# Four moves of instructions in a two-layer decoder step on eight cores: scale factors, own keys, scan fills, one exponential

## The chip, the cores and the metric

The kernel runs on the 8 cores of one Trainium2 chip, each with its own TensorE (PE in the profile, its weight loads PEld), VectorE (DVE), ScalarE (ACT), GpSimd (POOL) and SyncE (SP). The time is that of the slowest core, in microseconds (us), as a median of several executions.

## The reference

A prompt of 1024 tokens and eight samples of 4 tokens each pass through the same two layers. Layer 0 mixes by RWKV-7 and an S5 state space model, layer 1 by differential attention:

```
def rmsnorm(x, g):
    y = xf * lax.rsqrt(jnp.mean(xf * xf, axis=-1, keepdims=True) + RMS_EPS)
    return (y * g.astype(F32)).astype(x.dtype)
...
    cond = jax.nn.silu(c)
    for layer in range(DEPTH):
        mod = cond @ W['w_ada'][layer] + W['b_ada'][layer]
        sh_m, sc_m, g_m, sh_f, sc_f, g_f = jnp.split(mod[:, None, :], 6, axis=-1)
        h = rmsnorm(x, W['norm_mix'][layer]) * (1.0 + sc_m) + sh_m
        if layer % 2 == 0:
            y, shift1, wkv1, sre1, sim1 = rwkv_s5_mixer(h, shift0, wkv0, sre0, sim0, W)
        else:
            y, k_rows, v_rows = diff_attn_mixer(h, lam, attend, W)
        x = x + g_m * (y @ W['w_out'][layer])
        h = rmsnorm(x, W['norm_mlp'][layer]) * (1.0 + sc_f) + sh_f
        x = x + g_f * (jnp.square(jax.nn.relu(h @ W['w_up'][layer])) @ W['w_down'][layer])
```

The RWKV part goes through the tokens by a recurrence on a 64x64 state per head; its inputs r, k, v are one projection `z = h @ w_in_ab`, each token mixed with the one before. Attention makes two score matrices per head, one softmax each, and subtracts the second, scaled, from the first.

## The kernel before

Activations lie with features on the 128 partitions and tokens in the columns: x, h and the mixer's output are 8 tiles of 1028 columns (1024 prompt tokens and the core's 4 sample tokens). Layer 0 and the keys and values of layer 1 are computed on every core for the whole prompt; from the attention on, a core has only its own 128 query tokens. Five engine programs are written out by hand, each a fixed order; they meet only by semaphores. `when(step)` names a step of another engine, and the names of the steps behind an instruction are what it signals. Each engine waits for its own last instruction too, so VectorE and ScalarE go strictly one after the other.

The stages, with the times of the profile:

- **Modulation and first norm** (26 to 84 us). TensorE makes the rows of the conditioning product, `modulation`; ScalarE copies each (`mod_copied`) and, after a turn on TensorE, adds the bias (`mod_biased`). Between them ScalarE makes the mean square's inverse root (`std`). VectorE multiplies the 8 tiles by it (`first_norm`, `h_scaled`), `gains` makes the scale factors `(1 + scale) * norm weight`, and ScalarE applies them and the shift to each tile (`h_ready`), for which it waits for `gain`. TensorE's first z tile takes the tiles of h one by one as they become ready.
- **The scan** (148 to 738 us). The recurrence is cut into tiles of 128 tokens for a pair of heads, 8 tiles for each of 4 pairs. A tile goes through 13 stages of small matmuls (64x64) with copies between; a *slot* is one step of this pipeline, in which a tile and the one 7 stages ahead each do a stage, 56 slots per pair. Beside the stages a slot can hold: `prep` (decays, key norm and the like for the next half pair), `post` (group norm and gate of the half pair before), `few` (the samples), and **fills**, by which TensorE uses its free time: two matmuls per slot of the next pair's r, k, v projection (z, in 9 chunks), of its decay inputs (lwa), and the rows of the modulation of later norms ("ada" and "turn"). `PLAN` fixes the slot of each fill. TensorE issues the fills of slot s at the end of slot s; ScalarE and VectorE empty the bank one slot later (`late`). For a z chunk ScalarE scales the bank (`z_scaled`) and VectorE adds the shifted product (`z_mixed`), and only then the bank is free again. The fills use banks 6 and 7 in turn. On ScalarE, prep and post are: a square and a scaling (prep 0), two exponentials (prep 1), a logarithm (prep 3) and an exponential (prep 4), a square, a logarithm and an exponential (post). Logarithm, exponential and sigmoid each need their table loaded.
- **S5, output, MLP of layer 0** (738 to 1850 us), which the change leaves alone.
- **Keys** (1850 to 1948 us). 8 tiles of the key projection, in three matmuls of split operands each; ScalarE copies each tile into `kT`. VectorE then picks the core's own 128 key tokens by a sum over the 8 cores' blocks, each times a 0 or 1 of `core` (`own_rows`, `own_columns`): `kown`, which TensorE turns for the output p_k.
- **Values and attention** (1948 to 2159 us). `SIDE` lists for each of 32 units of the value projection what goes beside it: turns of cache pages ("turn"), their scores ("score"), and for the prompt's heads "scores", "exp" (ScalarE, two exponentials over 1024 keys), "probs" (VectorE), "pt" (turned probabilities), "o" (the head's output, copied by ScalarE). TensorE, VectorE and ScalarE all read this list and do their parts in its order.
- **The core's own tokens** (2159 to 2338 us).

In the profile nearly all instructions of TensorE have line L976, ScalarE's L2873 (activation) and L2876 (copy), VectorE's L1931 (two tensors), L1934 (scalar), L1937 (scalar and tensor), L1940 (copy): those of helpers. `h_buffer` holds h, `banks` is PSUM, `work` holds the scan's Z, XY and powers of the triangular inverse, `mix_buffer` its turned factors and masked grams (in the attention: kT and pages), `x_buffer` prep's and post's rows (in the attention: value rows, pages' turned copies, kown).

Of the kernel before, what the change touches and what calls it, by code (L numbers as in the profile page):

```python
# [32 lines left out]
KT = D // P  # L33
CORES = 8
# [138 lines left out]
def weight_stream(w):  # L173
# [37 lines left out]
             "mod_sums mod_copied mod_turned mod_biased ident_made",  # L211
    "norm": "squares ssq sq_added std h_ready h_scaled h_hi y_hi y_split x_part h_few",
    "split": "w_hi w_split split_used hid_sq hid_hi v_hi v_split v_used",
    "tile": "x_tile set_done set_part set_free relu hidden mixed weights_used z_scaled z_ready z_used z_copied",
    "mix_in": "lora_ready sg_ready lw_ready lwa_done lwa_made s0_in sout_out rwkv_done vecs_made",
    "prep": "prep_lc prep_sq prep_am e_l rk_ready kk_sum kk_clamped kk_norm bonus_sum bon prep_done",
    "post": "mean_sum centered qo_sq var_sum var_read gn_std gate_sum mix_half",
# [20 lines left out]
class Ledger:  # L238
# [22 lines left out]
    def when(self, *step):  # L261

        if self.known is None:
            return self.sem("first_build"), 1
        name, value = self.known[step]
        return self.sem(name), value
# [34 lines left out]
def smp(ap):  # L301
# [46 lines left out]
    5: (("turn", 0), ("exp", 1), ("probs", 1),),  # L348
    6: (("turn", 1), ("score", 0),),
    7: (("turn", 2), ("score", 1), ("scores", 2), ("pt", 1),),  # L350
    8: (("turn", 3), ("score", 2), ("o", 0), ("exp", 2), ("probs", 2),),
    9: (("turn", 4), ("score", 3), ("o", 1),),
    10: (("turn", 5), ("score", 4), ("pt", 2),),
    11: (("turn", 6), ("score", 5), ("scores", 3),),
# [1562 lines left out]
def vector_program(nc, block, led, m):  # L1917
# [5 lines left out]
    def _(ve):  # L1923
# [6 lines left out]
        def tt(out, x, y, op, *steps):  # L1930
            do(v.tensor_tensor(out, x, y, op), *steps)  # L1931
# [73 lines left out]
        def gains(layer, w):  # L2005

            sc, r = (SC_M, SC_F)[w], VEC[("norm_mix", "norm_mlp")[w]][0] + 8 * layer
            g = m.gain[:, layer, w, :, :]
            ts(g, m.modT[:, layer, sc:sc + 8, :], 1.0, ALU.add)
            tt(g, g, rep(m.vecT[:, r:r + 8], ND), ALU.mult, ("gain", layer, w))  # L2010

        def first_norm():

            next_set()
            ve.wait_ge(*when("std", (0, 0)))
            for k in range(KT):
                tt(m.hT[:, k, :], m.xT[:, k, :], m.rstd, ALU.mult, ("h_scaled", 0, 0, k))

        def split_norm(layer, w):
# [46 lines left out]
        r = VEC["rwkv_mu"][0]  # L2066
        ts(m.keep[:, :], m.vecT[:, r:r + ZT], -1.0, ALU.mult, 1.0, ALU.add, steps=[("keep",)])
        first_norm()
        ve.wait_ge(*when("mod_biased", ADA_FIRST - 1))
        gains(0, 0)  # L2070


        ve.wait_ge(*when("spilled", 0))
# [192 lines left out]

        ve.wait_ge(*when("key_minus_row"))
        ts(m.cmask, m.cmask, m.core[:, 0:1], ALU.is_gt, NEG, ALU.mult)
        ve.wait_ge(*when("kT_ready"))
        own_columns(m.kown, m.kT, ("k_own",))  # L2270

        def split_values(i, c):

# [585 lines left out]
def scalar_program(nc, block, led, m, a):  # L2859
# [4 lines left out]
    def _(ac):  # L2864
# [10 lines left out]
        def cp(out, x, *steps):  # L2875
            do(nc.scalar.copy(out, x), *steps)  # L2876
# [210 lines left out]
        for s, old, new, prep, post, step in slots():  # L3087
            for tile in (old, new):
                if tile:
                    scalar_rwkv_stage(ac, led, m, act, cp, *tile)  # L3090
            if prep:
                scalar_rwkv_prep(ac, led, m, act, *prep)
            if post:
                scalar_rwkv_post(ac, led, m, act, *post)
            if step is not None:
                scalar_few(ac, led, m, act, step)
            fill(late)
            late = PLAN.get(s, ())
            if post and post[0] == N_HALF - 1 and post[1] in U_COPY_IN_POST:
                u_copy(U_COPY_IN_POST[post[1]])  # L3100
                if post[1] == "exp":
                    ac.wait_ge(*when("s5_rows_in"))
                    act(c["DT"], c["LOGDT"], ACT.Exp, ("dt_exp",))
# [184 lines left out]
        for i in range(8):  # L3288
            n, s = next_set()
            ac.wait_ge(*when("set_done", n))  # L3290
            two = m.kT[:, i, 0:2 * CH].rearrange("p (c t) -> p c t", c=2)
            cp(two, banks[:, s:s + 2, 0:CH])
            cp(m.kT[:, i, 2 * CH:T], banks[:, s + 2, 0:T - 2 * CH], ("set_free", n), *([("kT_ready",)] if i == 7 else []))
            if i % 2:
                split_weights(AT_QKV + i // 2 + 2)

# [261 lines left out]
```

## Time and profile before

| | |
|---|---|
| median of 3 runs | 2360.28 us (2354.19 to 2361.72) |
| the profiled execution's own time | 2340.18 us |
| its span, slowest core (7) | 2338.2 us |
| spans of the other cores | 2323.7 to 2332.2 us |
| mean granted TensorE clock, core 7 | 0.957 of 2.4 GHz |
| TensorE matmul busy | 92% of the span |
| VectorE, ScalarE busy | 51%, 30% |
| chain that ended last | PE 72%, DVE 13%, issue 8%, ACT 5% |

A busy share is the time in which the engine had an instruction at work; matmuls are pipelined, so TensorE at 92% need not be at its peak. The chain is followed back from the last instruction, at each step to what released it. The clock is what TensorE was granted: 1 is 2.4 GHz, 0.5 is 1.2 GHz, and a value between is a mean over a stretch with both.

### The profile page before, as it was taken

The numbers are of one execution on the slowest core, as the hardware profiler recorded it, in microseconds if no ns is written. First come the engines' busy times: TensorE is split into PE (matmuls) and PEld (weight loads), VectorE is DVE, ScalarE is ACT, GpSimd is POOL, SyncE is SP. The second block draws the span as 40 slices with busy tenths as digits, with TensorE's granted clock in tenths as the row PEclk, the third lists the DMA queues.
The fourth block names the chain that finished last, engine by engine and source line by source line (L and its number), as shares of the span: only waits on it lengthen the run. The fifth ranks groups of instructions, "written<-read, shape, count | busy, mean of one in ns | idle before, by whom it ended". The sixth has DMA issues, their size and how long they took to land.

```text
span 2338.2 us, 45854 instructions; the slowest of 8 cores (2323.7 to 2338.2 us)
## 1 busy us (share of the span) xinstructions
PE 2142.9 (92%) x19695; PEld 1861.7 (80%) x19695; DVE 1182.1 (51%) x2249; ACT 704.7 (30%) x1297; POOL 73.5 (3%) x133
## 2 busy tenths in 40 slices
PE   6899899898888987799999999999999999999887
PEld 4556666666566876598999999999999898778887
DVE  4236655566644977435644554455445853442412
ACT  5434443454434223313211111111121422342100
POOL 1000000000000200000000000000000000111000
PEclk8899999999878989899999999999999999999998
DMA  9210301204222220030111111111111023325685
GB/s 297 77 37 21 108 13 53 86 20 129 95 94 81 65 91 20 19 118 28 54 55 37 37 55 55 37 37 55 55 37 45 28 73 103 97 91 172 200 241 155
DMA packets 150381, 185.11 MB, mean 79 GB/s; under 512 B 4494, under 2 KB 139061, under 8 KB 149924
## 3 DMA queue, kind: packets, MB, share of 16 engines
q1 hardware_dynamic: 142712, 162.06, 22.0%
q0 software_dynamic: 6576, 19.48, 2.8%
q8 instruction: 156, 2.56, 0.4%
q10 hardware_dynamic: 892, 0.65, 0.1%
q14 instruction: 45, 0.37, 0.0%
HBM read 176.02 MB, written 6.14 MB: 78 GB/s over the span
## 4 chain that ended last, share of the span: by engine, by line
PE 72%; DVE 13%; issue 8%; ACT 5%; ACTq 1%; DMA 0%; POOL 0%; DVEq 0%; POOLq 0%
PE banks L976 69%; DVE x_buffer L1937 3%; PE banks L980 3%; DVE work L1931 2%; DVE mix_buffer L1931 2%; DVE w_lo L1931 2%; ACT work L2873 1%; DVE work L1937 1%; ACT L2873 1%; ACT x_buffer L2873 1%; DVE h_buffer L1937 1%; DVE h_buffer L1931 1%; ACTq L2886 1%; ACT mix_buffer L2876 0%; DVE work L1940 0%
## 5 line engine op out<-in xcount | busy, mean ns | idle before, releaser
L1937 DVE SCALAR_TENSOR_TENSOR x_buffer<-banks,modT,x_buffer 128x684 f32<-128x684 f32 (+2 forms) x408 | 234.4, 575 | 136.2 <-PE banks L976 124.7
L1931 DVE TENSOR_TENSOR work<-work 128x64 f32<-128x64 f32 (+7 forms) x210 | 113.1, 539 | 311.4 <-ACT work L2873 305.7
L976 PE MATMUL banks<-h_hi,w_hi 128*128 128x342 f32 (+1 forms) x1152 | 246.5, 322 | 8.5 <-DVE h_lo L1937 5.6
L976 PE MATMUL banks<-h_hi,w_lo 128*128 128x342 f32 (+1 forms) x1152 | 245.7, 321 | 0.0
L976 PE MATMUL banks<-h_lo,w_hi 128*128 128x342 f32 (+1 forms) x1152 | 245.7, 321 | 0.0
L976 PE MATMUL banks<-h_buffer,weight_ring 128*128 128x342 f32 (+1 forms) x672 | 229.3, 475 | 13.8 <-ACT h_buffer L2873 9.8
L976 PEld LDWEIGHTS banks<-h_hi,w_hi 128*128 128x128 f32 x1152 | 194.2, 189 | 12.3 <-issue 8.5
L2873 ACT ACTIVATE work<-banks 128x256 f32<-128x256 f32 (+5 forms) x134 | 65.8, 491 | 442.0 <-PE banks L976 438.8
L976 PEld LDWEIGHTS banks<-h_hi,w_lo 128*128 128x128 f32 x1152 | 194.9, 189 | 0.0
L976 PEld LDWEIGHTS banks<-h_lo,w_hi 128*128 128x128 f32 x1152 | 194.6, 189 | 0.0
L976 PEld LDWEIGHTS banks<-h_buffer,weight_ring 128*128 128x128 f32 x672 | 121.8, 194 | 77.3 <-issue 27.4
L976 PE MATMUL banks<-work 64*64 64x64 f32 (+5 forms) x3262 | 171.8, 256 | 12.5 <-DVE work L1931 4.4
L976 PEld LDWEIGHTS banks<-work 64*64 64x64 f32 (+3 forms) x3262 | 126.2, 137 | 57.6 <-issue 27.8
L976 PE MATMUL banks<-hidden_hi,w_hi 128*128 128x342 f32 (+1 forms) x768 | 164.6, 322 | 6.8 <-DVE x_buffer L1937 6.8
L976 PE MATMUL banks<-work,weight_ring 128*128 128x132 f32 x1280 | 154.3, 286 | 16.7 <-DMA weight_ring<-in_w_up 7.4
L2876 ACT CAST w_hi<-weight_ring 128x2048 fp32r<-128x2048 f32 (+1 forms) x56 | 86.3, 1541 | 271.6 <-PE banks L976 269.2
L976 PEld LDWEIGHTS banks<-work,weight_ring 128*128 128x128 f32 x1280 | 153.3, 199 | 17.7 <-issue 8.1
L976 PE MATMUL banks<-hidden_lo,w_hi 128*128 128x342 f32 (+1 forms) x768 | 163.6, 321 | 0.0
L976 PE MATMUL banks<-hidden_hi,w_lo 128*128 128x342 f32 (+1 forms) x768 | 162.8, 320 | 0.0
L976 PEld LDWEIGHTS banks<-hidden_hi,w_hi 128*128 128x128 f32 x768 | 128.1, 189 | 11.4 <-DVE x_buffer L1937 11.3
L976 PEld LDWEIGHTS banks<-hidden_hi,w_lo 128*128 128x128 f32 x768 | 130.4, 189 | 0.0
L976 PEld LDWEIGHTS banks<-hidden_lo,w_hi 128*128 128x128 f32 x768 | 129.5, 188 | 0.0
(315 smaller groups left out, 3134.8 us busy)
## 6 DMA issues: line engine op xcount, KB each, us to landing
weight_ring<-in_w_ada SPq DMA_DIRECT2D x48, 1024.0 KB, 5.5
weight_ring<-in_w_up SPq DMA_DIRECT2D x32, 1024.0 KB, 5.4
weight_ring<-in_w_down SPq DMA_DIRECT2D x32, 1024.0 KB, 5.1
weight_ring<-in_diff_w_qkv SPq DMA_DIRECT2D x12, 1024.0 KB, 5.7
weight_ring<-in_w_out SPq DMA_DIRECT2D x8, 1024.0 KB, 6.7
weight_ring<-in_w_in_ab SPq DMA_DIRECT2D x12, 512.0 KB, 5.9
x_spill<-x_buffer SPq DMA_DIRECT2D x1, 4112.0 KB, 24.7
x_buffer<-x_spill SPq DMA_DIRECT2D x1, 4112.0 KB, 13.8
```

The lines of the kernel that those rows point to most:

```text
L976: return nc.tensor.matmul(out, lhsT, rhs, start=start, stop=stop)
L980: return nc.tensor.transpose(out, in_, m.ident[0:k, 0:k])
L1931: do(v.tensor_tensor(out, x, y, op), *steps)
L1937: do(v.scalar_tensor_tensor(out=out, in0=x, scalar=s, in1=y, op0=o1, op1=o2), *steps)
L2873: do(nc.scalar.activation(out, x, f, bias=bias, scale=scale, **kw), *steps)
L2876: do(nc.scalar.copy(out, x), *steps)
L2886: ac.dma_start(dst, src).then_inc(*sig("actdma", step, by=16))
```

## The change

Four edits, each a move of instructions within an engine's program.

1. First norm: VectorE makes the scale factors (`gains(0, 0)`, with its wait for the last bias) between the second and the third of the eight multiplies, no longer after them.
2. Own keys: VectorE picks them tile by tile, each behind ScalarE's copy of that tile (a new step `kT_part`), no longer all in one after the last copy.
3. Scan: in each slot ScalarE does the fills directly behind the stages, ahead of prep, post and few.
4. Unit 8 of `SIDE`: "exp" and "probs" of head 2 stand ahead of "o" of head 0.

```
-    8: (("turn", 3), ("score", 2), ("o", 0), ("exp", 2), ("probs", 2),),
+    8: (("turn", 3), ("score", 2), ("exp", 2), ("probs", 2), ("o", 0),),
...
             ve.wait_ge(*when("std", (0, 0)))
             for k in range(KT):
+                if k == 2:
+                    ve.wait_ge(*when("mod_biased", ADA_FIRST - 1))
+                    gains(0, 0)
                 tt(m.hT[:, k, :], m.xT[:, k, :], m.rstd, ALU.mult, ("h_scaled", 0, 0, k))
...
         first_norm()
-        ve.wait_ge(*when("mod_biased", ADA_FIRST - 1))
-        gains(0, 0)
...
-        ve.wait_ge(*when("kT_ready"))
-        own_columns(m.kown, m.kT, ("k_own",))
+        for i in range(KT):
+            ve.wait_ge(*when("kT_part", i))
+            cp(m.kown[:, i, OWN:TO], m.kT[:, i, TP:T])
+            own_rows(m.kown[:, i, 0:OWN], lambda c: m.kT[:, i, c * OWN:c * OWN + OWN], CORES, *([("k_own",)] if i == KT - 1 else []))
...
                     scalar_rwkv_stage(ac, led, m, act, cp, *tile)
+            fill(late)
+            late = PLAN.get(s, ())
             if prep:
                 scalar_rwkv_prep(ac, led, m, act, *prep)
             if post:
                 scalar_rwkv_post(ac, led, m, act, *post)
             if step is not None:
                 scalar_few(ac, led, m, act, step)
-            fill(late)
-            late = PLAN.get(s, ())
```

TensorE's order is the same in both. VectorE in the first norm, before and now (`work` is the inverse root, `x_buffer` x):

```order
-L1931 TENSOR_TENSOR h_buffer<-x_buffer,work 128x1028 x8
+L1931 TENSOR_TENSOR h_buffer<-x_buffer,work 128x1028 x2
 L1934 TENSOR_SCALAR gain<-modT 128x16
 L1931 TENSOR_TENSOR gain<-gain,vecT 128x16
+L1931 TENSOR_TENSOR h_buffer<-x_buffer,work 128x1028 x6
```

The two instructions on the gain now stand behind two multiplies instead of eight. Next ScalarE in the scan, at a place with modulation rows (first pair's end; `x_buffer` is prep's and post's rows: first two logarithms, then two exponentials), before:

```order
L2876 COPY mix_buffer<-banks 128x128
L2873 ACT_TABLE_LOAD
L2873 ACTIVATE x_buffer<-x_buffer 128x512 x2
L2873 ACT_TABLE_LOAD
L2873 ACTIVATE x_buffer<-x_buffer,eps 128x512
L2873 ACTIVATE x_buffer<-x_buffer 128x512
L2873 ACTIVATE modT<-banks,bT 128x2 x2
L2876 COPY modulation_rows<-banks 128x256
L2876 COPY mix_buffer<-banks 128x128
L2876 COPY work<-banks 128x128
```

and now:

```order
L2879 COPY mix_buffer<-banks 128x128
L2876 ACT_TABLE_LOAD
L2876 ACTIVATE x_buffer<-x_buffer 128x512 x2
L2876 ACTIVATE modT<-banks,bT 128x2 x2
L2879 COPY modulation_rows<-banks 128x256
L2876 ACT_TABLE_LOAD
L2876 ACTIVATE x_buffer<-x_buffer,eps 128x512
L2876 ACTIVATE x_buffer<-x_buffer 128x512
L2879 COPY mix_buffer<-banks 128x128
L2879 COPY work<-banks 128x128
```

The bias and the row's copy moved ahead of the second table load and the two exponentials. The same at a place with a z chunk (second pair; `chunk_edges` and `one_minus_mu` are the chunk's two instructions), before:

```order
L2876 COPY mix_buffer<-mix_buffer 128x2x64
L2876 COPY mix_buffer<-banks 128x128
L2873 ACT_TABLE_LOAD
L2873 ACTIVATE x_buffer<-x_buffer 128x512 x2
L2876 COPY chunk_edges<-banks 128x1
L2873 ACTIVATE work<-banks,one_minus_mu 128x342
L2873 ACT_TABLE_LOAD
L2873 ACTIVATE x_buffer<-x_buffer,eps 128x512
```

and now:

```order
L2879 COPY mix_buffer<-mix_buffer 128x2x64
L2879 COPY mix_buffer<-banks 128x128
L2879 COPY chunk_edges<-banks 128x1
L2876 ACTIVATE work<-banks,one_minus_mu 128x342
L2876 ACT_TABLE_LOAD
L2876 ACTIVATE x_buffer<-x_buffer 128x512 x2
L2876 ACT_TABLE_LOAD
L2876 ACTIVATE x_buffer<-x_buffer,eps 128x512
```

The chunk's two instructions moved ahead of the logarithms and their table. Over the whole scan ScalarE has two table loads fewer, 55 for 57 in the program; nothing else is added or taken away there.

## Rows read from the trace of the kernel before

**Rows 1.** Waits of TensorE, 148 to 640 us: total us, times, longest.

```profile
PE banks L976 <- DVE work L1937: 9.2, 9, 4.0
PE banks L976 <- ACT modulation_rows L2876: 8.8, 9, 2.5
```

**Rows 2.** Timeline, first norm: start us, us, engine, instruction, count [idle before <- releaser].

```profile
53.54 10.07 DVE L1931 TENSOR_TENSOR h_buffer<-x_buffer,work 128x1028 f32<-128x1028 f32 x8 [8.33 <-ACT work L2873]
56.22 0.56 ACT L2873 ACTIVATE modT<-banks,bT 128x2 f32<-128x2 f32 x2 [0.64 <-PE banks L976]
...
64.11 2.94 ACT L2873 ACTIVATE h_buffer<-h_buffer,modT,gain 128x1024 f32<-128x1024 f32 x3 [7.34 <-DVE gain L1931]
65.92 0.91 PE L976 MATMUL banks<-h_buffer,weight_ring 128*128 128x342 f32 x1 [9.80 <-ACT h_buffer L2873]
```

**Rows 3.** Stretches: us, busy PE PEld DVE ACT POOL, clock, DMA share, GB/s.

```profile
276.21:281.58 5.37, 5.37 (x50) 3.25 (x51) 2.85 (x6) 1.18 (x4) 0.00 (x0) 0.68 0.36 98
420.76:427.44 6.68, 6.68 (x51) 4.12 (x51) 2.83 (x6) 1.62 (x5) 0.00 (x0) 0.53 0.44 127
...
714.73:720.73 6.00, 6.00 (x47) 3.26 (x47) 1.74 (x4) 1.38 (x4) 0.00 (x0) 0.51 0.50 163
2017.64:2021.05 3.41, 3.41 (x17) 3.41 (x17) 0.58 (x1) 0.00 (x0) 0.00 (x0) 0.50 0.00 0
...
65.92:72.00 6.08, 6.08 (x11) 3.72 (x12) 1.20 (x8) 5.88 (x7) 0.00 (x0) 0.50 0.67 194
```

**Rows 4.** Timeline, picks of own keys and of the root's columns (1886).

```profile
1886.59 2.68 DVE L1937 SCALAR_TENSOR_TENSOR work<-work,core_sb 128x128 f32<-128x128 f32 x7
...
1948.52 0.18 DVE L1940 COPY x_buffer<-mix_buffer 128x32 f32<-128x32 f32 x1 [40.48 <-ACT mix_buffer L2876]
...
1949.53 9.21 DVE L1937 SCALAR_TENSOR_TENSOR x_buffer<-mix_buffer,core_sb,x_buffer 128x1024 f32<-128x1024 f32 x7
...
1960.97 2.57 ACT L2876 CAST w_hi<-weight_ring 128x512 fp32r<-128x512 f32 x4 [0.93 <-DMA weight_ring<-in_diff_w_qkv]
```

**Rows 5.** Timeline, scan, a place with modulation rows.

```profile
271.18 1.29 ACT L2873 ACTIVATE x_buffer<-x_buffer 128x512 f32<-128x512 f32 x2
...
272.49 1.28 ACT L2873 ACT_TABLE_LOAD   x1
...
275.79 0.37 ACT L2876 COPY modulation_rows<-banks 128x256 f32<-128x256 f32 x1
...
276.21 0.61 PE L976 MATMUL banks<-strip_pick,modulation_rows 128*128 128x2 f32 x4 [2.42 <-ACT modulation_rows L2876]
...
277.10 0.69 DVE L1931 TENSOR_TENSOR x_buffer<-banks,work 128x512 f32<-128x512 f32 x1
```

**Rows 6.** Timeline, scan, a place with a z chunk.

```profile
343.82 0.55 ACT L2873 ACTIVATE work<-banks,one_minus_mu 128x342 f32<-128x342 f32 x1
...
344.47 0.57 DVE L1937 SCALAR_TENSOR_TENSOR work<-banks,vecT,work 128x341 f32<-128x341 f32 x1 [2.27 <-ACT work L2873]
...
345.42 0.33 PE L976 MATMUL banks<-msk,mix_buffer 64*64 64x64 f32 x4 [1.49 <-DVE mix_buffer L1931]
...
347.10 0.27 ACT L2876 COPY mix_buffer<-banks 128x128 f32<-128x128 f32 x1
```

**Rows 7.** Timeline, attention, units 8 and 9.

```profile
2006.90 0.59 ACT L2876 COPY x_buffer<-banks 128x512 f32<-128x512 f32 x1 [0.40 <-PE banks L980]
...
2010.99 0.27 ACT L2876 COPY work<-banks 128x128 f32<-128x128 f32 x1 [3.50 <-PE banks L976]
2011.39 1.11 ACT L2873 ACTIVATE weight_ring<-banks,work 128x1024 f32<-128x1024 f32 x1
...
2014.31 0.17 DVE L2819 RECIPROCAL work<-work 128x2 f32<-128x2 f32 x1 [6.26 <-ACT x_buffer L2876]
...
2016.81 0.69 DVE L1940 COPY x_buffer<-banks 128x512 f32<-128x512 f32 x1
...
2017.64 3.65 PE L976 MATMUL banks<-weight_ring,x_buffer 128*128 128x128 f32 x16 [3.54 <-DVE x_buffer L1940]
```

More of the change, by code:

```diff
@@ L213 @@
     "split": "w_hi w_split split_used hid_sq hid_hi v_hi v_split v_used",
-    "tile": "x_tile set_done set_part set_free relu hidden mixed weights_used z_scaled z_ready z_used z_copied",
+    "tile": "kT_part kT_ready x_tile set_done set_part set_free relu hidden mixed weights_used z_scaled z_ready z_used z_copied",
     "mix_in": "lora_ready sg_ready lw_ready lwa_done lwa_made s0_in sout_out rwkv_done vecs_made",
@@ L3292, in _ @@
             cp(two, banks[:, s:s + 2, 0:CH])
-            cp(m.kT[:, i, 2 * CH:T], banks[:, s + 2, 0:T - 2 * CH], ("set_free", n), *([("kT_ready",)] if i == 7 else []))
+            cp(m.kT[:, i, 2 * CH:T], banks[:, s + 2, 0:T - 2 * CH], ("set_free", n), ("kT_part", i), *([("kT_ready",)] if i == 7 else []))
             if i % 2:
```

## Prediction, before the changed kernel ran

> **What bounds the kernel now.** I read the chain that ended last first: it is mostly TensorE, and what is not is a string of short stays on VectorE and ScalarE. So a change is worth what it takes out of TensorE's waits, plus what TensorE loses behind a wait by running at the lower of its two clock levels. Then came the list of who waited for whom in the scan (148 to 640 us). It names two waits that the ScalarE edit can touch: for the copies of the modulation rows, 8.8 us in 9 waits, and for VectorE's work tile, 9.2 us in 9 [rows 1]. Last the order of time around each of the four places.
>
> **Part 1, the first norm.** VectorE multiplies eight tiles of 1028 columns, 10.07 us from 53.54, so 1.26 us each; only then the scale factors are made, and ScalarE, which needs them for every tile, starts at 64.11. TensorE starts at 65.92 after 9.80 us of idleness. The bias that the factors need comes from ScalarE's pair of activations at 56.22 + 0.56 = 56.78 [rows 2]. With the factors behind the second tile VectorE reaches them at 53.54 + 2 x 1.26 = 56.06, waits until 56.8 and needs 0.5 us (before: from 63.61, the end of the eight, to 64.11). ScalarE starts at 57.3: 64.1 - 57.3 = **6.8 us** earlier. It needs 2.94 us for 3 of its 16 activations, so some 1.7 us per tile against VectorE's 1.26, and is never overtaken. Queued behind VectorE's new wait are six multiplies that ScalarE wants from about 60.6 on, when the first of them is 2 us old. TensorE ran its first 6.1 us at clock 0.50 [rows 3] and will do so again wherever it starts. No row read here shows when the first weights land, only that TensorE waited for ScalarE. I take 6.8; the bounds are 5 (a lower clock one step longer) and 7.5.
>
> **Part 2, own keys per tile.** Before, VectorE idled 40.48 us until the last K tile was copied at 1948.5 and then picked all keys, the seven long ones in 9.21 us. Yet what TensorE waits for there are the split value weights, and they landed only at 1960.97 [rows 4], after VectorE was done at 1958.7. So the finish at about 1951.7 releases nobody: **0 us**. Is the price hidden? Seven picks over 128 columns take 2.68 us [rows 4], so a tile with its multiply and copy costs about 3.15 and eight cost 25 us, against 10.2 in one piece. They fit into the 40 idle us, as a K tile comes every 11.4 us. Without that cover it would be +15 us. The bounds are 0 and +1.
>
> The Trainium skill (VectorE: DVE Perf Modes, section on the TRN2 errata) speaks against this part: an operation on SBUF pays a fixed time per instruction, so it asks for tiles of 512 elements or more. By that rule this part should lose. The trace agrees with its first half (0.38 us for 128 columns, 1.32 for 1024), and lets the engine's idle time decide.
>
> **Part 3, the scan: fills first on ScalarE.** The work is the same less two table loads; only its order within a slot changes, about 12 us of activations in 20 places. What it gives is read at the places where TensorE waits.
>
> (a) Modulation rows. ScalarE ends two logarithms at 271.18 + 1.29 = 272.47, then loads a table (1.28), runs two exponentials, biases (0.56) and copies the row (from 275.79, 0.37). TensorE wants that row at 276.21 - 2.42 = 273.79 [rows 5]. With the fills first the row is there at 272.5 + 0.56 + 0.04 + 0.37 = 273.5, and TensorE goes on at 273.8. The exponentials end 0.95 later, at 276.1, and the stage copy behind them (276.2) not later at all, as ScalarE's queue is as long as before. TensorE: strip products and sums at full clock until 275.4, eight short matmuls until 275.9, the wait for the stage copy until 276.5, two short groups until 277.5. Then it needs VectorE's sum at 277.10 to 277.79 [rows 5], now 0.6 later, at 278.4, because VectorE's norm stands behind the exponential. Gate sums of 1.05 us end at 279.45, and the next stage starts there instead of at 281.58: 2.1 us. So 5.66 us pass from the wanted row to that stage, whatever the clock did before. Four such stalls stand in the scan; behind the first, the second and the fourth TensorE was granted 0.68, 0.53 and 0.51 of its clock, so 1.2 GHz most of the time [rows 3]. For the second (wanted 2.42 ahead of 420.76, next stage 427.44) the same path gives 3.4; the third is like the first, 2.2. The fourth waits 2.07 us for the bias, ahead of 714.73. With the fills first the bias is there at 712.7, the sums end at 713.9, the stage copy still at 714.9, the short groups at 716.1, the gate sums at 717.3, and the next stage was at 720.73: 3.4. Sum 11.1.
>
> (b) z chunks. The copy of a chunk at 343.82 stands behind two logarithms; VectorE waits 2.27 us for it, and its stage work behind it makes TensorE wait 1.49 [rows 6]. ScalarE was free for the chunk 2.6 us earlier, so the 1.49 goes. But the stage copy at 347.10 [rows 6] comes no earlier and takes back up to 0.75 for a moment. Between 0.75 and 1.49 I take 1.3, at this place and its twin at 491.2, and 0.3 at 207.9: 2.9.
>
> That is 14. About one in three of the clock recoveries may not come, since other short waits stay, so I take **12.5 us**. The bounds are 0 (each displaced exponential becomes the next wait) and 16.
>
> The two table loads that go stood where ScalarE then waited for TensorE, so they count nothing. The Trainium skill (ScalarE: Activation LUTs, section What ACT_TABLE_LOAD costs) puts a switch at about 2.66 us with its drain, which would make 5.3 us for two if they lay on the path. The trace shows 1.28 each [rows 5], and by the rows the sum stays as it is.
>
> **Part 4, the exponential moved up.** In unit 8 ScalarE is free at 2006.90 + 0.59 = 2007.49, but waits for head 0's output until 2010.99 and starts the exponentials at 2011.39. VectorE's probabilities start at 2014.31, its copy of the turned page follows at 2016.81, and TensorE resumes at 2017.64 after 3.54 us [rows 7]. Moved up, the exponentials run from 2007.5 to 2010.0, inside the wait, so the output copy at 2010.99 is not late. The probabilities take 2.5 us and end at 2012.5 to 2013, before the page is turned at 2013.5. VectorE copies it 13.6 to 14.3, and TensorE resumes at 2014.4: 3.2 us. Its next 3.41 us ran at clock 0.50 [rows 3]; at full clock this is 1.8, as for the same 16 matmuls of the unit before: 1.6 more. **4.8 us**, bounds 3 and 5.
>
> **Sum.** 6.8 + 0 + 12.5 + 4.8 = 24.1 us of the profiled execution's 2340.2, that is 1.0%. Its time is 20 us below the median of the timed runs, 2360.3; the same gain on that gives 2336. Later waits for transfers don't eat it: weights are asked for when TensorE frees their place in the ring, so they move with it.
>
> **The rivals.**
> - *The scan gives it back.* The norm's exponentials come 0.6 to 1 us later at every place, and VectorE does its norm ahead of the next stage. For it: in (a) I already find TensorE waiting for VectorE's late sum. Against: ScalarE's queue does not get longer. Then 6.8 + 4.8 = 11.6 remain: 2349. Chance 0.2.
> - *The first tile or the attention is bound by something else* (first weights, a page, the clock at its lower level for longer). Against: no wait of TensorE for a transfer follows there. Without part 1: 17.3 us, 2343. Chance 0.1.
> - *Slower: ScalarE stands before a fill that isn't ready, with the exponentials behind it.* The place is each of the 109 fill steps of the scan. For it: the waits for TensorE's results now come before prep and post. Against: ScalarE takes up a fill one slot (2.6 us) after TensorE issued it, and behind a stage copy of the later slot. At 0.22 us of extra wait per step the gain is gone, from 0.3 us on it is slower, and at 0.5 the kernel takes 2390. Chance 0.03.
> - *All four changes hit covered work only*: 2358, no change that can be told. Chance 0.05.
> - *The skill's rule on small instructions holds*: VectorE's 15 extra us lie on the path at the K tiles. By rows 4 that needs its 40 us of idleness to be absent; then 24.1 - 15 = 9 us, 2351. Chance 0.02.
>
> **How the numbers follow.** The forecast has 0.6. Its own range is 2328 to 2343 (gain 17 to 32, the upper end for clock recoveries beyond those counted, and the spread of the runs). The range to hold 8 in 10 reaches to the first rival: 2325 to 2350. What a measurement of this kernel can tell from no change is about 0.3%, 7 us. Slower by more is the third rival alone, 0.03; within 0.3% the fourth and the low tail of the others, 0.08; faster 0.89.
>
> **What the profile of the changed kernel would show.** TensorE's idle time before the first z tile near 3 us, not 9.8. Own keys in eight groups, the last ending about 3.2 us after the last K copy, and TensorE's first value matmul no earlier against its neighbours. In the scan, the waits of 2.4 us for modulation rows and of 1.49 before the F level gone, new waits of under 1 us for VectorE behind them, and a higher mean clock than the 0.957 of before. In unit 8 no wait of 3.5 us. I am wrong if the waits vanish and the scan is as long as before, or if ScalarE idles before fills.

## The result and the profile after

| | before | changed |
|---|---|---|
| median | 2360.28 us (5 runs, 2354.19 to 2492.93 us) | 2335.91 us (5 runs, 2332.56 to 2338.24) |
| ratio | | 0.9913 (95%: 0.9900 to 0.9927) |
| the profiled execution's own time | 2340.18 us | 2334.84 us |
| span of core 7, granted clock | 2338.2 us, 0.957 | 2330.3 us, 0.948 |

The forecast was 2336 us. But the two profiles lie only 5 us apart, not 24, so the gain has to be looked for stage by stage. TensorE's instructions are the same 19695 in both programs and in the same order; each can be set beside its twin, and a stretch between two of them measured on every core. One thing must be kept out of that: in many executions, of before as of every other kernel, pairs of cores are granted 0.81 of the clock for a hundred us or more in all and take some 10 us or more longer, so below a stretch is the mean over the cores that had no 0.81 in it.

| stretch (us of before) | before | changed | difference |
|---|---|---|---|
| 50 to 66, up to the first z tile | 16.5 | 9.8 | -6.7 |
| 148 to 738, scan | 587.8 | 574.8 | -13.0 |
| 1850 to 1964, keys up to the first value matmul | 114.0 | 113.8 | -0.2 |
| 2010 to 2030, around unit 8 | 18.7 | 15.2 | -3.5 |

All rows of this section are of core 7, as those of before.

First norm, timeline (start us, us, engine, instruction, [idle before <- releaser]):

```profile
54.72 2.49 DVE L1931 TENSOR_TENSOR h_buffer<-x_buffer,work 128x1028 f32<-128x1028 f32 x2 [9.55 <-ACT work L2876]
...
59.27 0.56 ACT L2876 ACTIVATE modT<-banks,bT 128x2 f32<-128x2 f32 x2 [0.63 <-PE banks L976]
59.93 0.18 DVE L1934 TENSOR_SCALAR gain<-modT 128x16 f32<-128x16 f32 x1 [2.72 <-ACT modT L2876]
60.14 0.17 DVE L1931 TENSOR_TENSOR gain<-gain,vecT 128x16 f32<-128x16 f32 x1
60.35 7.54 DVE L1931 TENSOR_TENSOR h_buffer<-x_buffer,work 128x1028 f32<-128x1028 f32 x6
60.40 8.03 ACT L2876 ACTIVATE h_buffer<-h_buffer,modT,gain 128x1024 f32<-128x1024 f32 x9 [0.57 <-DVE gain L1931]
...
62.21 6.01 PE L976 MATMUL banks<-h_buffer,weight_ring 128*128 128x342 f32 x11 [3.03 <-ACT h_buffer L2876]
```

TensorE waits 3.03 us, not 9.80 [rows 2], and the stretch is 5.9 us shorter on this core. The factors are now bound by the last bias: VectorE stands 2.72 us for it, as in this execution the bias came 3 us later than in that of before (and VectorE's first multiply 1.2 us later). ScalarE starts on h 0.57 us after the bias has ended.

Scan, TensorE's waits in the stretch of rows 1 (total us, times, longest):

```profile
PE banks L976 <- DVE work L1937: 8.9, 8, 4.0
...
PE banks L976 <- ACT mix_buffer L2879: 6.3, 4, 2.5
...
PE banks L976 <- ACT modulation_rows L2879: 1.5, 6, 0.3
```

The waits for modulation rows fell from 8.8 us to 1.5 [rows 1]; what is new is `ACT mix_buffer`, a stage's copy. The line of VectorE's `work` hardly moved: the 1.49 us waits before the F level were not in it (they are put down to `mix_buffer`, [rows 6]), and my reading of rows 1 was wrong there. The place of rows 5 now:

```profile
273.16 1.29 ACT L2876 ACTIVATE x_buffer<-x_buffer 128x512 f32<-128x512 f32 x2
...
275.07 0.37 ACT L2879 COPY modulation_rows<-banks 128x256 f32<-128x256 f32 x1
...
275.46 1.28 ACT L2876 ACT_TABLE_LOAD   x1
275.70 0.61 PE L976 MATMUL banks<-strip_pick,modulation_rows 128*128 128x2 f32 x4
...
277.51 0.63 ACT L2876 ACTIVATE x_buffer<-x_buffer 128x512 f32<-128x512 f32 x1
278.17 0.27 ACT L2879 COPY mix_buffer<-banks 128x128 f32<-128x128 f32 x1
278.24 0.69 DVE L1931 TENSOR_TENSOR mix_buffer<-mix_buffer,x_buffer 128x512 f32<-128x512 f32 x1 [0.71 <-ACT x_buffer L2876]
...
278.58 0.45 PE L976 MATMUL banks<-work,mix_buffer 64*64 64x64 f32 x8 [1.28 <-ACT mix_buffer L2879]
```

No wait before the strip products (2.42 in rows 5), but 1.28 us before the next stage, for a copy behind table and exponentials, and 0.71 us on VectorE before its norm. At a place with a z chunk (rows 6):

```profile
341.51 0.55 ACT L2876 ACTIVATE work<-banks,one_minus_mu 128x342 f32<-128x342 f32 x1
...
343.18 0.57 DVE L1937 SCALAR_TENSOR_TENSOR work<-banks,vecT,work 128x341 f32<-128x341 f32 x1
...
347.39 0.27 ACT L2879 COPY mix_buffer<-banks 128x128 f32<-128x128 f32 x1
347.51 0.29 DVE L1937 SCALAR_TENSOR_TENSOR mix_buffer<-work,msk 128x128 f32<-128x128 f32 x1
...
347.80 0.45 PE L976 MATMUL banks<-work,mix_buffer 64*64 64x64 f32 x8 [0.98 <-DVE mix_buffer L1937]
```

VectorE no longer waits for the chunk (2.27 us in rows 6); TensorE's wait of 1.49 us is gone and one of 0.98 stands behind it, now for a masked gram of VectorE.

Clock, the stretches of rows 3 found by their instructions (us, busy PE PEld DVE ACT POOL, clock, DMA share, GB/s):

```profile
62.21:68.06 5.85, 5.85 (x12) 3.54 (x13) 5.55 (x5) 5.65 (x7) 0.00 (x0) 0.55 0.87 239
275.70:282.51 6.81, 5.53 (x56) 3.14 (x51) 5.01 (x9) 4.41 (x9) 0.00 (x0) 0.75 0.78 211
...
417.81:424.48 6.67, 4.98 (x50) 2.53 (x51) 5.00 (x9) 4.28 (x9) 0.00 (x0) 0.85 0.77 225
...
704.82:709.36 4.54, 3.37 (x47) 1.97 (x48) 3.56 (x7) 3.00 (x6) 0.00 (x0) 1.00 0.48 150
2011.85:2013.84 1.99, 1.99 (x18) 1.99 (x19) 0.69 (x1) 0.35 (x1) 0.28 (x1) 1.00 0.48 109
```

Behind the second modulation row 0.85 for 0.53, behind the fourth 1.00 for 0.51, in unit 9 1.00 for 0.50. Behind the first it is 0.75 for 0.68 on this core, where the clock fell once more behind the new wait of 1.28 us; on the seven other cores the same instructions had 1.00. At full clock they took 5.85 to 5.88 us, where the prediction had 5.66 from the wanted row to the next stage.

Keys, and unit 8:

```profile
1944.72 0.17 DVE L1940 COPY x_buffer<-mix_buffer 128x4 f32<-128x4 f32 x1 [8.19 <-ACT mix_buffer L2879]
...
1945.25 2.67 DVE L1937 SCALAR_TENSOR_TENSOR x_buffer<-mix_buffer,core_sb,x_buffer 128x128 f32<-128x128 f32 x7
...
1958.10 2.57 ACT L2879 CAST w_hi<-weight_ring 128x512 fp32r<-128x512 f32 x4 [1.03 <-DMA weight_ring<-in_diff_w_qkv]
1958.82 0.69 DVE L1931 TENSOR_TENSOR w_lo<-weight_ring,w_hi 128x512 fp32r<-128x512 f32 x1 [10.90 <-ACT w_hi L2879]
```

```profile
2004.91 1.11 ACT L2876 ACTIVATE weight_ring<-banks,work 128x1024 f32<-128x1024 f32 x1
...
2007.39 0.27 ACT L2879 COPY work<-banks 128x128 f32<-128x128 f32 x1
...
2011.85 2.02 PE L976 MATMUL banks<-weight_ring,x_buffer 128*128 128x128 f32 x16 [0.36 <-DVE x_buffer L1940]
```

The last picks end at 1947.9, 3.2 us behind the last K copy, and VectorE idles 10.90 us before the split weights. In unit 8 the wait of 3.54 us is 0.36, and the 16 matmuls take 2.02 us for 3.65 [rows 7].

### The profile page after: what moved, and what is told of

It is laid out like the page before. It is cut to its first block, busy times and chain, and to the rows that moved or that the text cites. A ratio compares the mean times of both kernels' runs of the same rounds, so it can differ in the third digit from the quotient of the medians.

```text
span 2333.1 us, 45922 instructions; the slowest of 8 cores (2311.5 to 2333.1 us)
## 1 busy us (share of the span) xinstructions
PE 2164.8 (93%) x19695; PEld 1878.8 (81%) x19695; DVE 1196.1 (51%) x2312; ACT 703.4 (30%) x1295; POOL 73.6 (3%) x133
## 4 chain that ended last, share of the span: by engine, by line
PE 73%; DVE 13%; issue 7%; ACT 5%; ACTq 1%; POOL 0%; DVEq 0%; POOLq 0%
PE banks L976 71%; DVE x_buffer L1937 3%; PE banks L980 3%; DVE work L1931 2%; DVE mix_buffer L1931 2%; DVE w_lo L1931 2%; ACT work L2876 1%; DVE work L1937 1%; ACT L2876 1%; DVE h_buffer L1937 1%; ACT x_buffer L2876 1%; ACTq L2889 0%; ACT mix_buffer L2879 0%; DVE work L1940 0%; ACT modT L2876 0%
## 5 line engine op out<-in xcount | busy, mean ns | idle before, releaser
L1937 DVE SCALAR_TENSOR_TENSOR x_buffer<-banks,modT,x_buffer 128x684 f32<-128x684 f32 (+2 forms) x408 | 234.5, 575 | 137.1 <-PE banks L976 125.6
L976 PE MATMUL banks<-h_buffer,weight_ring 128*128 128x342 f32 (+1 forms) x672 | 237.6, 489 | 7.0 <-DVE work L1937 4.0
L976 PE MATMUL banks<-work,weight_ring 128*128 128x132 f32 x1280 | 161.6, 295 | 9.4 <-DVE work L1937 4.6
L976 PEld LDWEIGHTS banks<-work,weight_ring 128*128 128x128 f32 x1280 | 160.9, 208 | 10.1 <-issue 8.1
L976 PEld LDWEIGHTS banks<-hidden_hi,w_hi 128*128 128x128 f32 x768 | 128.2, 189 | 11.5 <-DVE x_buffer L1937 11.3
```

The lines of the kernel that those rows point to most:

```text
L976: return nc.tensor.matmul(out, lhsT, rhs, start=start, stop=stop)
L1937: do(v.scalar_tensor_tensor(out=out, in0=x, scalar=s, in1=y, op0=o1, op1=o2), *steps)
```

## The experiments

Each was timed in turns with the kernel before (ratio with 95% interval; the last two have none) and profiled once. "Pair span" is the mean span of those core pairs that ran without the 0.81 stretches (in most kernels the spans fall into two clumps with a gap of some 5 to 12 us; 6 to 60 pairs in the lower, standard error 0.4 to 1.5 us), with that of before from the same session. Two of the figures depend on where the lower clump is cut: "modulation rows only", which has no clear gap, and "exponentials held", which is 2311.1 if it is cut at its widest gap.

| kernel | ratio | pair span (before) | scan, 148 to 738 |
|---|---|---|---|
| first edit alone | 0.9952 (0.9908 to 0.9996) | 2317.3 (2325.5) | 586.1 |
| second alone | 0.9977 (0.9945 to 1.0010) | 2324.3 (2325.5) | 585.7 |
| third alone | 0.9936 (0.9905 to 0.9968) | 2312.3 (2325.5) | 574.8 |
| fourth alone | 0.9973 (0.9938 to 1.0008) | 2322.4 (2325.5) | 586.4 |
| all four again | 0.9961 (0.9910 to 1.0013) | 2304.9 (2324.0) | 574.6 |
| third, modulation rows only | 0.9958 (0.9922 to 0.9995) | 2319.3 (2324.0) | 582.4 |
| third, z chunks only | 1.0023 (0.9977 to 1.0068) | 2321.5 (2324.0) | 584.1 |
| all four, exponentials held | 0.9978 (0.9924 to 1.0032) | 2308.9 (2324.0) | 581.9 |
| all four, root and reciprocal | 1.0144 (1.0029 to 1.0260) | 2358.0 (2327.0) | 627.8 |
| second, keys uncovered | 1.0042 (0.9981 to 1.0103) | 2340.9 (2327.0) | 586.3 |
| all four, swapped and held | none | 2303.6 (2323.3) | 575.4 |
| all four, swapped | none | 2303.0 (2323.3) | 573.3 |

The four kernels that leave the scan alone show how far that stretch differs from execution to execution: 585.7 to 586.4, against 587.8 in the profile of before. Their mean, 586.1, is the better mark.

**The third edit alone**, and no other line of the change:

```diff
                     scalar_rwkv_stage(ac, led, m, act, cp, *tile)
+            fill(late)
+            late = PLAN.get(s, ())
             if prep:
...
-            fill(late)
-            late = PLAN.get(s, ())
```

> The kernel before with the third edit alone (ScalarE's fills ahead of prep, post and few in each slot of the scan). My theory: the scan is where most of the gain is made. Between the two profiles at hand the stretch from 148 to 738 us became 10.7 us shorter in the mean over the cores, so this kernel is 8 to 14 us faster than before, a ratio of 0.994 to 0.997, with TensorE's wait for the modulation rows down from 2.4 us to under 0.6 each. Rival one (the scan gives it back): ratio 0.999 to 1.001, and the waits turn up again behind VectorE's norm. Rival two: the scan's shortening came from edits elsewhere or from another clock, then the stretch is as long as before here.

574.8 us: 11.3 us shorter than the mark, 13.2 us in pair spans. The first rival is out: nothing like a whole give-back. The mean clock of its eight cores was 0.961 to 0.967, over the 0.957 to 0.963 of before. Place by place, against the mean of the first, second and fourth edit alone (idle: of TensorE; lost: time times one minus the granted clock):

| place (us of before) | foreseen | measured | idle | lost |
|---|---|---|---|---|
| 200 to 262, z chunk | -0.3 | -0.3 | -0.3 | 0 |
| 262 to 335, first modulation rows | -2.1 | -1.8 | -0.9 | -1.1 |
| 335 to 400, z chunk | -1.3 | -1.9 | -1.1 | -0.6 |
| 400 to 480, second rows | -3.4 | -3.1 | -0.8 | -2.6 |
| 480 to 555, z chunk | -1.3 | -0.9 | -1.2 | +0.6 |
| 555 to 610, third rows | -2.2 | -2.4 | -0.8 | -2.3 |
| 700 to 738, fourth rows | -3.4 | -1.1 | -0.7 | -0.1 |

Something came where nothing was foreseen: from 738 to 1102 us, behind the scan, this kernel took 362.3 us. The six kernels in which the rows stand behind prep and post (before, the three other edits alone, chunks only, keys uncovered) took 363.7 to 363.9; seven in which they stand ahead took 362.0 to 363.0 (the profile of the changed kernel above has no core without 0.81 there). TensorE's idle time there is the same, 40.9 us; the difference is clock.

**The first edit alone.**

```diff
             for k in range(KT):
+                if k == 2:
+                    ve.wait_ge(*when("mod_biased", ADA_FIRST - 1))
+                    gains(0, 0)
...
-        ve.wait_ge(*when("mod_biased", ADA_FIRST - 1))
-        gains(0, 0)
```

> The kernel before with the first edit alone (scale factors between the second and third multiply). My theory: TensorE's first z tile starts 6.7 us earlier, as in the two profiles, but between there and the scan 4.6 us were given back in them. If that is bound to the early start (more time at a lower clock before the scan), this kernel is 2 to 4 us faster, a ratio of 0.998 to 0.999. Rival: the give-back was that one execution's clock, not the edit's; then the whole 6.7 us are kept and the ratio is 0.997.

From 50 to 66 us it is 7.0 us shorter. From 66 to 148 us the six cores without 0.81 took 84.2 us for 84.0 before: nothing is given back. What the profile of the changed kernel lost there was the 0.81. The rival holds: the whole is kept, 8.2 us in pair spans.

**The fourth alone.**

```diff
-    8: (... ("o", 0), ("exp", 2), ("probs", 2),),
+    8: (... ("exp", 2), ("probs", 2), ("o", 0),),
```

> The kernel before with the fourth edit alone (exponential of head 2 ahead of the output of head 0 in unit 8). My theory: the 3.5 us wait goes and with it the low clock behind it: 3.5 to 4.8 us, a ratio of 0.998 to 0.9985, just under what the timing can tell; the profile decides, by the distance between TensorE's instructions on both sides of the place. Rival: the output copy becomes late instead and TensorE waits elsewhere in units 8 to 10: nothing.

15.2 us for 18.7 around unit 8, on every core, so 3.5 us in the mean; but 2.1 us on core 0 and 4.8 on core 7, since before they differ (17.3 to 20.0 us). 3.1 us in pair spans. Even the mean of before is high: the seven kernels without this edit took 17.4 to 18.8 us here, 18.2 in the mean, so 3.0 us is the better figure. And some of it is given back further on. From 2030 to 2159 us those seven took 127.5 to 128.7 us (127.9 in the mean), the seven with the edit 128.6 to 129.3 (128.9), with the same 7.5 us of idle time. The difference lies in the clock, and nearly all of it between 2090 and 2120 us, around a wait of 2.76 us that every kernel has at 2105: TensorE lost 0.8 us there by the lower clock without the edit and 1.7 with it. So the fourth edit is worth about 2 us.

**The second alone, and without its cover.** Alone:

```diff
-        own_columns(m.kown, m.kT, ("k_own",))
+        for i in range(KT):
+            ve.wait_ge(*when("kT_part", i))
...
```

> The kernel before with the second edit alone (own keys picked tile by tile). My theory: hidden on both sides, 0 us, a ratio of 0.999 to 1.001; VectorE has 15 us more work between 1858 and 1952 us and is idle for more than 15 us there still. Rival one (the price of eight times as many small instructions shows): up to 15 us slower, ratio 1.006. Rival two (the split value weights and the first value matmul come earlier): 2 to 3 us faster, ratio 0.999.

114.4 us for 114.0 in the keys' stretch: nothing. Then the same small picks, all behind the last copy (against the edit just shown):

```diff
-        for i in range(KT):
-            ve.wait_ge(*when("kT_part", i))
+        ve.wait_ge(*when("kT_ready"))
+        for i in range(KT):
...
```

> The kernel before with own keys picked in eight groups of small instructions, but all of them behind the last K tile's copy, so that none of it lies in VectorE's 40 us of idleness. The prediction put the price of the 8 x 9 small instructions at 25 us against 10.2, and said that only the cover makes it nothing. My theory: picks from 1948.5 to about 1973.5 us, the split value weights (w_lo) 12 us late, TensorE stands about 10 us ahead of its first value matmuls and loses 1 to 2 more by the lower clock behind it: 10 to 12 us slower, ratio 1.004 to 1.005. Rival: the weights or the attention's later slack take it up: under 3 us.

Timeline, core 4, first and last of the eight groups:

```profile
1950.51 0.17 DVE L1940 COPY x_buffer<-mix_buffer 128x4 f32<-128x4 f32 x1 [40.48 <-ACT mix_buffer L2878]
...
1973.70 2.68 DVE L1937 SCALAR_TENSOR_TENSOR x_buffer<-mix_buffer,core_sb,x_buffer 128x128 f32<-128x128 f32 x7
1976.41 2.87 DVE L1931 TENSOR_TENSOR w_lo<-weight_ring,w_hi 128x512 fp32r<-128x512 f32 x4
...
1977.24 0.55 PE L976 MATMUL banks<-w_hi,h_hi 128*128 128x256 f32 x1 [12.10 <-DVE w_lo L1931]
```

25.9 us of picks, TensorE stands 12.10 us, the stretch is 125.6 us (11.6 more), and 2.3 us more go in the next one by a lower clock: 13.9 us in pair spans. So the price of the small instructions is real, and VectorE's idle time is all that pays it.

**All four again.**

> The changed kernel once more, with all four edits, beside the kernel before and the partial ones on one chip. In the one profile of it at hand all cores spent 50 to 80 us in stretches granted 0.81 of the clock, which neither the profile of before nor the edits' own profiles show on undisturbed cores. My theory: those stretches come with the execution, not with the code, and hid part of the gain. Then on cores without them the edits' shares add up: 6.9 (first norm), 13 (scan) and 3.5 (unit 8), so their spans lie 22 to 25 us under the undisturbed cores of before (2326 us), at 2301 to 2305 us. Rival: the denser program itself is granted the 0.81 more often; then hardly a core of it is free of such stretches and the spans stay at 2311 us and above.

Pair spans of 2304.9 us, 19.1 less than before, on 15 of 52 pairs. The rival's spans of 2311 and more are what the rest has. The parts' sum in pair spans is 8.2 + 1.2 + 13.2 + 3.1 = 25.7, with an error of some 2 us, as each part is taken against the same spans of before. By stages this kernel gained 6.9 in the first norm, 11.5 in the scan, 0.9 behind it and 3.0 around unit 8, and lost 1.4 behind that: 20.9 us, which agrees with its pair spans within the errors of both. Whether the rest of the parts' 25.7 is more than error, these runs don't show. Nor do they settle whether 0.81 is granted more often: 29% of the changed kernel's pairs were free of it here and 44% of those of before in the same session.

**The third edit in halves.** ScalarE's fills are divided by kind: `early` ahead of prep, post and few, the rest behind.

```diff
+            early = [f for f in late if f[0] in ('ada', 'turn')]
+            rest = [f for f in late if not (f[0] in ('ada', 'turn'))]
+            fill(early)
...
-            fill(late)
+            fill(rest)
```

(and the other kernel with `('z', 'lwa')` in their place).

> The kernel before with the third edit for modulation rows only: z chunks and decay inputs stay behind prep, post and few. My theory: of the scan's 13 us, those around the four waits for a modulation row and its bias stay (each wait of 2.4 us becomes one of 1.2 us for a stage copy, and the clock no longer falls behind it), and the two places with z chunks lose theirs. 8 to 11 us off the stretch from 148 to 738 us. Rival: the z chunks carry half or more of it, then 4 to 7 us.

> The kernel before with the third edit for z chunks and decay inputs only: modulation rows stay behind prep, post and few. The other half of the sum: my theory gives 2 to 4 us off the stretch from 148 to 738 us (waits of 1.49 us before 345 and 491 gone, about 0.9 of them back as a wait for the stage copy behind them), with the four waits for modulation rows at 2.4 us as before. Rival: half of the 13 us or more.

Against the mark of 586.1 the rows give 3.7 us and the chunks 2.0; together they give 11.3. Idle time adds up (3.3 and 1.9 us of 62.0, both 5.4), the lower clock doesn't. Stretch 405 to 500 us of core 0, before and with rows only, chunks only and both:

```profile
405.00:500.00 95.00, 86.21 (x1340) 58.25 (x1340) 55.43 (x151) 49.23 (x110) 0.00 (x0) 0.95 0.27 74
```

```profile
405.00:500.00 95.00, 87.33 (x1342) 60.22 (x1342) 57.17 (x155) 50.55 (x113) 0.00 (x0) 0.92 0.24 74
```

```profile
405.00:500.00 95.00, 86.27 (x1353) 58.43 (x1351) 56.62 (x152) 50.74 (x113) 0.00 (x0) 0.96 0.25 74
```

```profile
405.00:500.00 95.00, 87.05 (x1364) 58.80 (x1362) 61.11 (x164) 49.37 (x114) 0.00 (x0) 1.00 0.19 55
```

With rows only the fall at 420 us is gone, but on five of the eight cores one comes at 435 us, on two at 424 and 427, and on six one at 493 to 497; with chunks only the one at 420 stays and new ones come at 351 and 364. Only with both does this stretch keep the full clock on this core. The chunks are worth what my theory said, the rows less than either theory did: more than half of the third edit's gain is clock, which neither half wins alone. Each half was profiled once; but the pair spans say the same, 4.7 us with rows only, 2.5 with chunks only and 13.2 with both.

**Taking the new waits away.** First, the exponentials behind the next slot's stage copies (one column of the first stays in its place, so that the table is loaded there):

```diff
...
+            for h in kept:
+                act(m.RN[:, 1:], m.RN[:, 1:], ACT.Exp, ("kk_norm", h[0][0]), scale=-0.5, bias=m.eps[:, 2:3])
+                scalar_rwkv_post(ac, led, m, act, *h[1])
...
```

> The changed kernel with one more move, meant to take the new wait away: where ScalarE runs the two exponentials of prep and post (7 slots), one column of the first is done at once, so that the table is loaded there, and the rest of both stands behind the stage copies of the next slot. My theory says that the new waits of 1.0 to 1.3 us (at the places of 278.6, 347.5, 423.6, 493.3 and 569.2 us) are stage copies that stand behind these exponentials; they fall under 0.4 us each, the norm on VectorE comes 0.3 us later, and the scan is 3 to 6 us shorter than with the four edits. Rival: VectorE's norm becomes the next wait at the same places and the scan is as long or up to 3 us longer.

Core 4, the place of rows 5:

```profile
270.86 0.45 PE L976 MATMUL banks<-work,mix_buffer 64*64 64x64 f32 x8 [0.19 <-ACT mix_buffer L2879]
...
272.24 0.69 DVE L1931 TENSOR_TENSOR mix_buffer<-mix_buffer,x_buffer 128x512 f32<-128x512 f32 x1 [1.34 <-ACT x_buffer L2876]
...
274.50 1.12 PE L976 MATMUL banks<-work 128*128 128x512 f32 x2 [2.13 <-DVE x_buffer L1931]
```

The wait for the copy is 0.19 us as meant, but TensorE then waits 2.13 us for a sum that stands behind VectorE's norm, as the rival said. The scan is 7 us longer, more than the rival's 3. Second, no exponential at all:

```diff
-        act(m.RV, m.RV, ACT.Ln)
-    elif name == "exp":
-        act(m.RV, m.RV, ACT.Exp, ("gn_std", h), scale=-0.5)
+        act(m.RV, m.RV, ACT.Sqrt, ("gn_std", h))
...
+    elif name == "exp":
+        ve.wait_ge(*when("gn_std", h))
+        V_["do"](m.nc_vector.reciprocal(m.RV, m.RV))
```

> The changed kernel with the two inverse roots of the scan made in another way: ScalarE takes a square root in place of the logarithm, VectorE one reciprocal of 128x512 each in place of ScalarE's exponential a slot later. ScalarE loses two exponentials and one table load at each of the 8 places, VectorE gets two reciprocals. My theory: what the third edit left is the stage copy behind table and exponentials; here these are gone, so the new waits of 1.28 (278.6), 0.99 (347.5), 1.23 (423.6), 0.99 (493.3) and 1.18 us (569.2) go too, and the stretch from 148 to 738 us is 18 to 22 us shorter than before where the third edit alone gives 13. If a reciprocal takes the 0.69 us of VectorE's other operations of this size, undisturbed cores end near 2297 us. Rival: VectorE is what TensorE waits for at these places, and two more operations ahead of its stage work cost as much or more: the scan as with the four edits, or longer, above all if a reciprocal takes far over 0.7 us.

```profile
270.59 3.35 DVE L2507 RECIPROCAL x_buffer<-x_buffer 128x512 f32<-128x512 f32 x1
...
273.98 3.35 DVE L2478 RECIPROCAL x_buffer<-x_buffer 128x512 f32<-128x512 f32 x1
...
277.71 0.69 PE L976 MATMUL banks<-work,mix_buffer 64*64 64x64 f32 x8 [4.37 <-DVE work L1940]
```

A reciprocal takes 3.35 us, not 0.69, and TensorE waits 4.37. The kernel is 31 us slower than before, and its scan 53 us longer than with the four edits. Third, post's exponential first and prep's behind the stage copies, and as a control the mere swap:

```diff
+            if kept:
+                scalar_rwkv_prep(ac, led, m, act, *kept)
+                kept = None
             fill(late)
             late = PLAN.get(s, ())
+            if prep and post and prep[1] == 4 and post[1] == "exp":
+                kept, prep = prep, None
```

> The changed kernel, with the two exponentials of prep and post taken apart at the 7 places: post's, which VectorE's norm waits for one slot later, is done first; prep's, which nobody wants for two slots, stands behind the next slot's stage copies. At the places with modulation rows (278.6, 423.6, 569.2 us) TensorE now waits 1.2 to 1.3 us for the stage copy behind both and VectorE's norm 0.7 us for the second. My theory: both waits shrink by the 0.65 to 0.72 us of one exponential, TensorE's to 0.4 to 0.6 each (VectorE's masked gram is then next); at the places with z chunks (347.5, 493.3) the wait of 0.99 is for that masked gram and stays. The stretch from 148 to 738 us is 2 to 3 us shorter than with the four edits. Rival: the held exponential delays the copies behind it as much as it frees the first one, and nothing is gained.

> As the one before, but only the order of the two exponentials is changed (post's first), and both stay ahead of the next slot's stage copies. TensorE's 1.2 to 1.3 us waits for the stage copy then stay, and only VectorE's 0.7 us wait ahead of its norm goes. My theory: the stage copy sets the end there, so TensorE gains nothing at these waits, and under 1 us in the whole stretch. Rival: VectorE's norm sets what follows (its sum at 280 us), then this gains as much as the kernel that also holds the exponential.

Core 0 of the first:

```profile
268.28 0.63 ACT L2876 ACTIVATE x_buffer<-x_buffer 128x512 f32<-128x512 f32 x1
...
268.94 0.27 ACT L2879 COPY mix_buffer<-banks 128x128 f32<-128x128 f32 x1
...
269.24 0.72 ACT L2876 ACTIVATE x_buffer<-x_buffer,eps 128x512 f32<-128x512 f32 x1
...
269.35 0.45 PE L976 MATMUL banks<-work,mix_buffer 64*64 64x64 f32 x8 [0.52 <-ACT mix_buffer L2879]
```

The wait fell to 0.52 us as foreseen, and idle time in the scan from 57.1 us to 55.0; with the swap alone the 1.27 us stay and idle time is 54.7 (on four cores). So my theory of the swap missed: in idle time it gains as much as the kernel that also holds the exponential, as its rival said. In time neither shows beyond the spread: 575.4 and 573.3 us for 574.6, pair spans of 2303.6 and 2303.0 (6 pairs each) for 2304.9. At the z chunks my reading missed: there too the wait of 0.99 us fell, to 0.23, so the gram was not alone in setting it, and 1.29 us stayed a moment later. No version here is shown to beat the four edits.

## Why the prediction was right or wrong

- **First norm, 6.8 us:** 6.7 in the changed kernel, 7.0 alone; TensorE's wait 3.0 as foreseen. Right. (ScalarE's 2.94 us for three activations are 1.96 us per tile, not 1.7; nothing hung on it.)
- **Own keys, 0 us:** right, and the sentence "without that cover it would be +15 us" bears out: VectorE was 15.7 us later (25.9 for 10.2), TensorE 11.6 + 2.3. The rule of the Trainium skill weighed there (VectorE: DVE Perf Modes, section The TRN2 errata) holds for the instructions, whose 128 columns took 0.38 us each, and decides nothing while the engine is idle.
- **Scan, 12.5 us:** 11.3 alone and 11.5 with all four. The path at the first modulation rows was read rightly: the stage copy stands 3.64 us behind the masked products' start (278.17 - 274.53), as before (276.19 - 272.56 = 3.63). The term that was mis-sized is the fourth place, 3.4 foreseen and 1.1 measured. Its wait was read on core 7, where it is 2.07 us; on four cores of before it is only 1.24 to 1.28. And though it went, the clock lost in 700 to 738 us stayed (4.7 us for 4.8), so the clock won on the few us behind the wait was lost again nearby. The discount for clock recoveries that don't come took 1.5 us off the 14 of the places; 2.7 were missing, and the reason was not seen: recoveries hang on both halves of the edit at once. The 1.5 us that the same edit won behind the scan stand in no term, so that 12.5 comes near the edit's whole worth is partly luck. The predicted fall of "VectorE's work tile" from rows 1 didn't come, as the 1.49 us waits weren't in that row.
- **Unit 8, 4.8 us:** exactly that on core 7, but 3.5 in the mean of the cores, 3.0 against all kernels without the edit, and some 2 after what is given back behind it. The wait and the low clock were read on the core where they were longest (3.54 us, against 2.87 in the mean of eight), and that a recovered clock can be lost at a later wait, here at 2105 us, was put at nothing. The term is about twice too large.
- **Mean clock over 0.957:** missed in the changed kernel's profile (0.948 on core 7), where 177 us were granted 0.81. On pairs without that it is 0.963, for 0.961 of before.
- **Sum, 24.1 us:** the stages gave 20.9, the pair spans 19.1, the first timing 24.4. That 2336 met 2335.91 is in part chance. In the first timing no pair of the changed kernel had a span under 2316 us, against 2305 without the 0.81, and the medians compare each execution's slowest core. In the later session, beside 34 runs of before, the ratio was 0.9961 (0.9910 to 1.0013); that holds 19 us (0.9918) and leaves room for less, but the forecast's own 0.990 lies just outside.

## What to carry to other kernels

Price a moved instruction by following the one it was moved past: at the place shown the displaced exponential came back as a shorter wait, 1.28 for 2.42 us, and holding both exponentials back made things worse. A wait is worth its length plus the clock behind it; but here much of that clock was won only when the neighbouring waits went too, and some was lost again at a wait 90 us later. So try such edits together as well as apart, and measure the stages behind the edited one. Read a term on all cores, not on the slowest alone; and work on an idle engine may grow 2.5 times at no cost, as long as it ends inside that idleness.

## What the runs showed of the hardware

A third granted clock. All four again, cores 4 and 6, which belong to one die (cores 4 to 7), the same 30 us of the scan:

```profile
190.00:220.00 30.00, 27.72 (x444) 18.17 (x448) 21.26 (x57) 18.36 (x37) 0.00 (x0) 1.00 0.12 37
```

```profile
190.00:220.00 30.00, 29.78 (x409) 19.24 (x408) 15.88 (x46) 14.75 (x34) 0.00 (x0) 0.81 0.01 2
```

Core 6 is granted 0.81, core 4 all. It came to pairs (0 and 1, 2 and 3, ...) alike, at times to both pairs of a die (cores 0 to 3 of this execution from 2174 to 2304 us), in the profiles of 11 of the 13 kernels other than before, mostly between 70 and 230 us, 738 and 1102, and 2159 and 2337. Core 6 of this execution had 307 us of it, yet none from 1200 to 1300 us, where its TensorE was busy for 99%:

```profile
1200.00:1300.00 100.00, 99.17 (x625) 98.61 (x624) 49.05 (x62) 18.92 (x19) 0.00 (x0) 1.00 0.13 43
```

The Trainium skill (TensorE: Matmul & The Clock Gate, section Seeing it yourself) names such a state, 13/16 of the clock for a whole die under dense matmuls. The level agrees (13/16 is 0.8125); that it always takes a whole die and holds through dense work doesn't, by these rows.

VectorE's reciprocal of 128x512 took 3.35 us where its sums, products and copies of that size mostly take 0.69 to 0.75. The Trainium skill (VectorE: DVE Perf Modes, section First, the fixed hardware budget) says that it runs as an iterative divide with a repeat count of 8; the trace shows a factor of 4.9.
